# Four casting loads of the gate weights, moved from blocks 2 to 5 to blocks 5 to 7 of the v tiles

**Profile.** How to read it: one execution, slowest core, us unless ns; L and a number is a source line. 1 busy time by engine, 2 the same in 40 slices (tenths; PEclk the granted TensorE clock), 3 DMA queues, 4 the chain that set the end, 5 groups by cost and what they waited for, 6 DMA issues and landing times.

```text
span 1033.1 us, 17846 instructions; the slowest of 8 cores (1023.4 to 1033.1 us)
## 1 busy us (share of the span) xinstructions
PE 975.9 (94%) x5928; PEld 480.9 (47%) x5928; DVE 552.8 (54%) x1048; ACT 409.6 (40%) x709; POOL 119.2 (12%) x188
## 2 busy tenths in 40 slices
PE   1489999999999989899999999999999999999997
PEld 1344444444444545455555554454444444444443
DVE  4653344455336756475766666565643736436243
ACT  1052354444325535253635352236244252432511
POOL 1010022112100101000100000001211202112011
PEclk9989999999999999999999999999999999999999
DMA  8985678887779779889988672435445444463332
GB/s 267 321 256 192 225 181 222 243 197 206 184 197 247 209 213 258 245 231 241 273 192 268 174 205 64 173 119 216 164 161 210 146 177 163 153 244 114 123 143 102
DMA packets 132560, 204.49 MB, mean 198 GB/s; under 512 B 82246, under 2 KB 90438, under 8 KB 125304
## 3 DMA queue, kind: packets, MB, share of 16 engines
q1 hardware_dynamic: 123656, 178.72, 55.8%
q0 software_dynamic: 8816, 24.64, 10.2%
HBM read 160.99 MB, written 50.74 MB: 205 GB/s over the span
## 4 chain that ended last, share of the span: by engine, by line
PE 86%; DMA 8%; SPq 2%; issue 1%; DVE 1%; ACT 1%; POOL 0%; DVEq 0%; POOLq 0%; ACTq 0%
PE ps L695 29%; PE ps L742 21%; PE ps L674 21%; PE ps L784 9%; DMA sb_T<-taps_scratch 3%; PE ps L687 2%; DMA sb_ada<-w_ada 2%; DMA sb_ada<-w_in 2%; SPq L416 2%; PE ps L722 1%; PE ps L704 1%; PE ps L660 1%; DMA conv_scratch<-sb_Gw 1%; ACT sb_junk L824 0%; DVE sb_acc L963 0%
## 5 line engine op out<-in xcount | busy, mean ns | idle before, releaser
L674 PE MATMUL ps<-sb_wa,sb_hT 128*128 128x512 bf16 x1024 | 229.3, 385 | 7.6 <-DVE sb_wa L969 5.5
L695 PE MATMUL ps<-sb_hT,sb_wb 128*128 128x512 bf16 x1024 | 234.6, 383 | 0.0
L674 PEld LDWEIGHTS ps<-sb_wa,sb_hT 128*128 128x128 bf16 x1024 | 100.4, 99 | 129.9 <-issue 16.8
L695 PEld LDWEIGHTS ps<-sb_hT,sb_wb 128*128 128x128 bf16 x1024 | 98.2, 99 | 108.5 <-issue 4.2
L742 PE MATMUL ps<-sb_wout,sb_sga 128*128 128x512 bf16 x512 | 121.0, 379 | 0.0
L742 PE MATMUL ps<-sb_wout,sb_ybt 128*128 128x512 bf16 x512 | 121.0, 379 | 0.0
L784 PE MATMUL ps<-sb_wb,sb_hT 128*128 128x512 bf16 x512 | 114.7, 379 | 0.0
L695 PE MATMUL ps<-sb_hT,sb_wg 128*128 128x512 bf16 x512 | 111.8, 379 | 0.0
L1012 DVE SCALAR_TENSOR_TENSOR sb_Gt<-sb_th,ps 128x512 bf16<-128x512 bf16 x64 | 43.8, 686 | 107.1 <-ACT sb_th L842 107.0
L928 ACT ACTIVATE sb_sgb<-ps 128x512 bf16<-128x512 f32 x64 | 38.2, 596 | 146.7 <-PE ps L695 146.7
L842 ACT ACTIVATE sb_th<-ps 128x512 bf16<-128x512 f32 x64 | 38.2, 597 | 142.8 <-PE ps L674 142.8
(11 more groups left out here) (73 smaller groups left out, 871.3 us busy)
## 6 DMA issues: line engine op xcount, KB each, us to landing
sb_T<-taps_scratch SPq DMA_DIRECT2D x32, 1024.0 KB, 10.5
sb_xt<-x SPq DMA_DIRECT2D x32, 512.0 KB, 7.6
sb_hT<-hT_scratch SPq DMA_DIRECT2D x16, 1024.0 KB, 7.8
sb_xres<-x SPq DMA_DIRECT2D x32, 512.0 KB, 3.6
out<-sb_xres POOLq DMA_DIRECT2D x31, 512.0 KB, 3.0
sb_Gw<-glu_scratch SPq DMA_DIRECT2D x8, 1344.0 KB, 13.6
conv_scratch<-sb_Gw SPq DMA_DIRECT2D x8, 1029.0 KB
sb_ada<-w_ada SPq DMA_DIRECT2D x16, 512.0 KB, 8.6
```

The source lines that it names most:

```text
L674: mm = pe.matmul(ps[:, bs[s], :], lhsT=hT[:, (t // 4) % 2, j, (t % 4) * 128:(t % 4) * 128 + 128], rhs=wa[:, s, j, 512 * u:512 * u + 512], ...
L695: mm = pe.matmul(ps[:, b, :], lhsT=w[:, j, c * 128:(c + 1) * 128], rhs=hT[:, n % 2, j, :], start=(j == 0), stop=(j == KD - 1))
```

**Starting point.**

- three timed runs: 1038.19, 1094.19, 1217.4 us (median 1094.19)
- the profiled execution: 1034.67 us
- its span, slowest core (5): 1033.1 us
- spans of the other cores: 1023.4 to 1031.9 us
- busy: PE / DVE / ACT / POOL: 94% / 54% / 40% / 12%
- bytes over HBM: 160.99 MB read, 50.74 MB written
- queue q1 (SyncE's): 178.72 MB, 55.8% of 16 engines' span
- queue q0 (GpSimd's): 24.64 MB, 10.2%
- PE's waits for `sb_T`, whole span: 7.1 us in 3 pieces, the longest 3.9 us
- the same on cores 0, 2, 4, 6 (290 to 690 us): 4.0, 5.7, 4.0, 2.5 us
- first matmul that reads `wg`: at 680.1 us

**Task.**

```python
D_MODEL = 1024; BATCH = 8; SEQ = 4096; CONV_WIDTH = 31; CHUNK = 128
def reference(x, c, ...):
    mod = jnp.einsum("bd,de->be", jax.nn.silu(c), w_ada) + b_ada
    shift, scale, gate = jnp.split(mod, 3, axis=-1)
    h = rms_norm(x, norm_g) * (1.0 + scale[:, None, :]) + shift[:, None, :]
    z = jnp.einsum("bsd,de->bse", h, w_in)          # 1024 -> 6 * 1024
    a, a_glu, a_gate, u, v, b_gate = jnp.split(z, SPLITS, axis=-1)
    # group A: GLU, depthwise conv (31), LayerNorm, swish, times the SiLU gate
    y_a = silu(layer_norm(dwconv(a * sigmoid(a_glu)) + conv_b)) * silu(a_gate)
    # group B: spatial gating over chunks of 128 positions
    y_b = u * (w_s @ layer_norm(v) + b_s) * silu(b_gate)
    y = jnp.einsum("bse,ed->bsd", jnp.concatenate([y_a, y_b], -1), w_out)
    return rms_norm(x + gate[:, None, :] * y, final_g)
```

**Modification.** The loads stand in the same GpSimd program and bring the same pieces in the same order. They were issued in front of v_rstd of tiles 8, 12, 16 and 20 (the first tiles of blocks 2 to 5, counted from 0), now in front of tiles 22, 24, 26 and 28 (the third tile of block 5, the first and third of block 6, the first of block 7).

```diff
             for t in range(4 * NB):
-                if 8 <= t < 24 and t % 4 == 0:
-                    cast(wg, 2, ld_wg, (t - 8) // 2, (t - 8) // 2 + 2)
+                if 22 <= t < 30 and t % 2 == 0:
+                    cast(wg, 2, ld_wg, t - 22, t - 20)
                 v_rstd(t)
```

**After the run.** The kernel now needs 0.64% less time.

The changed kernel takes 1030.54 us (median of 6 runs, lowest 1029.72); the kernel before takes 1038.19 us (median of 6, lowest 1036.41). The ratio is 0.9936, with a 95% interval of 0.9924 to 0.9947: 0.64% faster, about 6.6 us of 1038, clear of the noise and within 2%.

The account below looks back on a forecast made before the run. TensorE was taken to bound the stretch, 94% busy; of 9.6 us lost, about 7 would return, 2 to 4 counting. From the profiled 1034.67 and lowest timed 1038.19 us it predicted 1035 us, range 1025 to 1098.

Parts of the forecast that it names:

- The cause: Blocks 1 and 2: two casting loads lie near TensorE's tap-tile waits of 2.60 us before 383.50 and 3.87 us before 425.52.
- a backlog of 4.8 us less ahead of each: Ahead of the tap tiles near both waits: without the casting loads, queued DMA work shrinks by 4.8 us in each place.
- the gain that counts is 2 to 4 us: Whole kernel: of about 7 us regained on the profiled core, 2 to 4 us shortens the time.
- one of them will then set the end: Across cores: the slowest other core, ending 1.2 us earlier than the profiled one, then sets the end.
- the second pair: The last two moved loads: meet an almost idle DMA, share 0.12 at 612 to 624 us.
- most of the 9.6 us: Profiled core: both tap waits plus lowered clock cost 2.6 + 1.7 + 3.9 + 1.4 = 9.6 us; say 7 regained.
- The slower side: Block 5: 9.6 us of added traffic makes two new 5 us waits, nothing regained, about 1050 us; slower by over 2%, chance 0.04.
- the first pair: The first two moved loads: go to the end of block 5's v tiles, before full DMA, share 1.10 at 562 to 574 us.

**Why the prediction was right, and where it was not.**

**The cause was named rightly.** The prediction said that the casting loads near 360 and 411 us make TensorE wait for tap tiles near 381 and 423 us, and that moving them away gives this back. The main cause of the measured gain of 0.64% (ratio 0.9936, about 6.6 us) is exactly these two loads. With only them moved the kernel took 0.9928 of the time before; with only the other two moved 1.0007; with all four left early as well as issued late, 1.0028. Each load has its own wait: with the load of tile 12 alone moved, the waits near 423 us fell from 3.08 us (mean of eight cores) to nothing, those near 381 us went from 1.52 to 1.21 only, and the ratio was 0.9963. It is mainly the time that their bytes take of the DMA engines: with small loads of 1/32 of the bytes, but as many packets (544) and issues, in the early places, the ratio was still 0.9952 (0.9940 to 0.9964). Whether the rest is a price of issues and packets or noise is open.

How the load reaches the tap tile was said as a backlog of 4.8 us less ahead of each. On the profiled core the first tile was issued 3.7 us earlier and landed in 7.8 us for 10.5, 6.4 us sooner in all; the second landed in 19.5 us for 23.9. So the size was about right, but about half of it was, in the first place, a shorter hold of SyncE's issue (by 3.3 us), which the prediction didn't name; in the second place it was the tile's own landing.

**The size was not.** The step that failed is "the gain that counts is 2 to 4 us", because "the other cores wait less for taps, and one of them will then set the end". The gain is 6.6 us. That the others wait less holds for cores 0, 2, 4 and 6, whose waits were given with the kernel before (4.0, 5.7, 4.0 and 2.5 us); cores 1, 3 and 7, which end closest behind core 5, were not among them. I had taken the slowest of the other cores, 1.2 us behind, as a floor, but those near it (1031.9, 1031.9 and 1030.4 us) had 6.6, 6.6 and 7.7 us of the same waits and lost them too. What one core loses, all eight lose by the same cause, and the slow ones are slow by it: the cores with 2.5 to 4.0 us of tap waits ended at 1023.4 to 1025.7 us, those with 6.6 to 7.7 us at 1030.4 to 1033.1. The time of 1035 us doesn't follow from one base: the stated gain gives 1031 to 1033 us from the profiled 1034.67, and 1034 to 1036 from the timed 1038.19; measured were 1030.54. That the time fell into the stated 1025 to 1098 us says nothing for the argument, since this range would have held no gain, and a loss of several per cent, as well.

**The price of the new places was missed.** The prediction said that the second pair meets an almost idle DMA at 612 to 624 us, share 0.12. That stretch was the wrong one. A load in front of tile t leaves right behind tile t - 1, so these ran from 593 to 612 us on core 5 of the changed kernel, where the share is 1.02 at 603 to 615 us and was 0.89 in the kernel before. On its slowest core the loads of w_out held SyncE's issue for 21.74 us (8.8 to 11.0 us on the cores of the kernel before), the last tap tile left at 614.31 us, and TensorE waited 3.02 us for it at 623.75. Four cores had such a wait and none before. With the last two loads left in their old places no core had it, and the ratio was 0.9928; its interval (0.9916 to 0.9940) overlaps that of the whole change, so a price of these two loads in the time isn't shown by this pair. With all four issued in both places the kernel took 1.0028 of the time before (1.0015 to 1.0041), which shows that loads in the new places can cost.

**Part of the gain comes back as another wait.** The forecast took "most of the 9.6 us" back on the profiled core, core 5. At 381 and 423 us they did come back: there TensorE was 8.15 us ahead of the kernel before. But near 455 us, where before the eight cores had 0.03 us of tap wait on average, the change has 2.06 us, and 1.28 us with only the first two loads moved. By the trace, TensorE now comes there earlier than the tap tile does: no casting load runs near, and the tile lands at 456.4 us on this core, for 462.9 in the kernel before. On that core the waits fell from 7.1 to 4.1 us in all, and its first gate tile came 5.2 us earlier (674.9 us for 680.1).

**The slower side did not come**, since the first pair, in block 5, made no core wait there, although the DMA share right behind it, at 562 to 574 us, was 0.99 (1.10 before). A page on the DMA queues in the Trainium skill (DMA: Bandwidth & Descriptors, Queues, rings and completion order) says that the engines take turns between queues packet by packet. The traces agree in so far as a load on GpSimd's queue lengthened the hold on SyncE's issue (13.25 us without it, 16.59 with it). What that issue waits for while it is held is not shown.

**What to carry to other kernels.**

Where a load has slack before its first use, put it by what stands in the same stretch on the other queues: here moving two loads of 1 MB was worth the whole gain (ratio 0.9928), moving the other two had no effect (1.0007), and the same four issued late, three of them within 8 us some 35 us ahead of the next stage, gave back more than half of it (0.9974). Find the stretch by the time when the instruction before it on its engine ends, not by the tile in its condition. Before you call one core's wait off the path because another core is close behind, look whether that one waits for the same thing.

**What was not expected of the hardware.**

A wait costs more than its length, but not always. After 2.60 us on core 5 of the kernel before, the sixteen matmuls behind it took 5.30 us and the granted clock of 385 to 390 us was 0.69:

```profile
385.00:390.00 5.00, 5.00 (x28) 2.20 (x27) 0.56 (x2) 0.68 (x2) 0.00 (x0) 0.69 0.68 277
```

With the load of tile 12 alone moved, a wait of 2.58 us before the same matmuls was followed by 3.62 us at a granted clock of 1.00. After 3.68 us, with the loads of tiles 16 and 20 moved (core 0), they took 6.23 us at 0.50. The rows of these two kernels, in this order:

```profile
384.00:389.00 5.00, 4.91 (x43) 2.74 (x44) 1.67 (x4) 0.78 (x2) 0.00 (x0) 1.00 0.60 233
385.00:390.00 5.00, 5.00 (x14) 1.73 (x12) 1.39 (x3) 0.00 (x0) 0.00 (x0) 0.50 0.57 228
```

The Trainium skill (TensorE: Matmul & The Clock Gate, Part 1: The HAM clock gate) has two states of this clock, 1.2 and 2.4 GHz; 0.50 and 1.00 are these two, and 0.69 is a stretch with both. So the price of such a gap is not read from its length alone: these three cost 1.7, 0 and 2.6 us beside themselves (5.30, 3.62 and 6.23 less 3.62).

DMA issues on SyncE can be held for 11 to 22 us with no semaphore behind it that the profile shows (the loads of w_out at 592 us: 11.03 us before, 21.74 us on the slowest core of the change), and all that stands behind them in program order is late with them.
